# The statistics of the norms between the blocks of the projections, in a two-model kernel on one core

## The chip, the cores and the metric

The kernel runs on one NeuronCore of a Trainium2 chip. The metric is the time of one execution on the device in microseconds (us), the median of several runs. The profile is that of one execution.

## What is computed

Two small models run one after the other on 256 tokens of 1024 channels. The first has two layers (a convolution with retention, then an S5 mixer), each followed by a feed-forward part. The second has a Mamba-2 layer and a sliding-window attention layer, each followed by a gated embedding. What matters here is that every residual is followed by a norm over the 1024 channels of each token, and that the next projection needs the normed values:

```python
def _rmsnorm(x, g):
    xf = x.astype(jnp.float32)
    y = xf * lax.rsqrt(jnp.mean(xf * xf, axis=-1, keepdims=True) + EPS)
    return (y * g.astype(jnp.float32)).astype(x.dtype)
...
        x = x + gate_m * mix
        h = _rmsnorm(x, norm_g[layer, 1]) * (1.0 + scale_f) + shift_f
        x = x + gate_f * (jnp.square(jax.nn.relu(h @ w_fc1[layer])) @ w_fc2[layer])
...
        h = h + mamba2_mixer(...)
        g = jax.nn.sigmoid((rms_norm(h, norm_w) @ gate_w).astype(jnp.float32))
```

## The kernel before

All activations lie transposed: `xT` is 8 tiles of 128 channels by 256 tokens, in four pairs. The channels are on the partitions, so the sum over channels is a matmul of a 128x128 matrix of ones with the squares. The engines are programmed by hand, one list of instructions each, and meet through semaphores.

**Projections.** The weights come in blocks of 1024 x 256 (1 MB each), in the order of `weight_plan`, through a ring of four slots: the sync engine (SP) sends block b once block b-4 is done (`blocks_done`). `project` (L1293) multiplies one block and fills one PSUM bank with two tiles of output; `project_deep` (L1310) does the same for an output that takes two blocks (`ssm_out`) or four (`fc2`). From `glu` on, the phases in `SPLIT_LO` are split: the weights are taken apart into a high part (ScalarE, ACT, L811, in `round_to`) and a low part (VectorE, DVE, L1889, or POOL, L758), the activations too, and each product is three matmuls (L1278, L1280, L1282). The others are plain fp32 matmuls (L1285). `w_high` has two slots, so the rounding of a block waits for the block two before it.

**Residuals.** DVE adds each finished unit of output to its pair of tiles of `xT` and raises `x_ready` (L1949, for the glu L2269 and L2273, in the second model L2459, for the embedding L2472 and L2474). The version numbers in the calls count the residuals: pair p of version v is ready at 4v + p + 1.

**Norms.** There are nine, 0 to 8. For norm i, `norm_squares` on ACT (L847) loads the table for logarithm and exponential (`log_and_exp`, L843), and squares each pair once `x_ready` says so (L854). `norm_stats` on the tensor engine (PE, L1356) multiplies the eight tiles of squares with the ones into the bank `STAT` (L1363), waiting for each pair (`sq_ready`). `norm_rstd` on ACT (L857) makes the reciprocal root by `lnv` (L861) and `rstd` (L862), and then DVE scales the tiles to `hT` (L1940, L2279, L2303, L2320, L2328). On both ACT and PE this stands as one piece behind the last block of the projection that leads to the residual. The squares lie in `sq`, for norms 3 and 7 in `big`.

**Where the norms stand.** Norm 1 follows `w_out` (four blocks, each followed on PE by one `modulation`, whose weights `ada_w` POOL loads as slots come free). Norm 2 follows `fc2_0` (four units of four blocks, with S5 tables built between units); before it ACT and DVE compute the rotation tables `rot_cos` and `rot_sin`. Norm 3 follows `glu` (eight blocks: a Sigmoid on ACT after each even one, product and residual on DVE after each odd one). Norm 4 follows `fc2_1`; norm 5 is taken of norm 4's output. Norm 6 follows `ssm_out`, norm 8 `attn_out`; in `embedding`, PE first does `ple_proj` (L1767, 32 records) and then the norm, and then the four blocks of `ple_gate`. Norm 7 follows `ple_gate_0`, whose units each go through a Sigmoid on ACT (L1156), a product and a residual on DVE. Behind it come `kv` (plain) and `q`.

The S5 parameters and the first blocks of `fc1_0` go out on SP's queue behind each other, in the middle of `w_out` (L680 to L699), and so the first `w_fc` block is sent only when these are out.

## Time and profile before

| what | value |
|---|---|
| time, median of 3 runs | 1404.34 us (1403.9 to 1406.63) |
| profiled execution | 1400.26 us, of it 1398.5 us span |
| PE busy | 1208.0 us, 86% |
| VectorE busy | 784.0 us, 56% |
| ScalarE busy | 518.7 us, 37% |
| GpSimd busy | 164.5 us, 12% |
| mean granted clock of PE | 0.92 |

The span runs from the first to the last instruction of the core. Each fp32 matmul stands in the trace as two records, each with a weight load of its own (PEld). Matmuls are pipelined, so the duration of one record is longer than its pitch to the next.

### The profile page before, as it was taken

The page shows a single profiled execution, that of the slowest core. Times are in us where ns is not written, and L with a number is a line of the kernel's source. Part 1 is how long each engine was busy: PE and PEld are TensorE (multiplying, and loading weights), DVE is VectorE, ACT ScalarE, POOL GpSimd, SP SyncE. Part 2 cuts the span into 40 slices and gives each one's busy share as a digit, 9 for nine tenths or more (in the row PEclk, how much of TensorE's full clock was granted, in tenths as well). Part 3 has the DMA queues.
Part 4 walks back from the last instruction along what each step waited for, and adds up shares of the span by engine and source line. Part 5 has one row for each costly group of instructions (what it writes and reads, how often), then busy time and mean ns, then how long its engine had stood idle before and what let it go on. Part 6 is the DMA issues. An engine that isn't in the chain of part 4 may idle for free.

```text
span 1398.5 us, 21667 instructions
## 1 busy us (share of the span) xinstructions
PE 1208.0 (86%) x9250; PEld 1070.8 (77%) x9250; DVE 784.0 (56%) x1328; ACT 518.7 (37%) x857; POOL 164.5 (12%) x129
## 2 busy tenths in 40 slices
PE   5899888879979998658999999788798799887797
PEld 3688566668868887357899999788786698776697
DVE  1177312875554466775566543489776445467545
ACT  2112312211210006424455534434465535357634
POOL 0111100100000000010000000156454100041000
PEclk8999989989989998868899999889998799998899
DMA  9977659658866883899455556234332054342141
GB/s 294 354 250 242 212 125 264 208 191 279 315 228 216 150 289 114 288 248 137 136 179 184 183 192 194 65 103 135 112 105 91 31 190 142 94 131 78 61 136 45
DMA packets 203204, 244.36 MB, mean 175 GB/s; under 512 B 27173, under 2 KB 187557, under 8 KB 198885
## 3 DMA queue, kind: packets, MB, share of 16 engines
q1 hardware_dynamic: 187528, 182.24, 42.8%
q0 software_dynamic: 11280, 42.78, 10.3%
q10 hardware_dynamic: 4300, 17.96, 3.3%
q8 instruction: 73, 1.20, 0.4%
q14 instruction: 23, 0.18, 0.0%
HBM read 224.16 MB, written 18.81 MB: 174 GB/s over the span
## 4 chain that ended last, share of the span: by engine, by line
PE 65%; DVE 17%; DMA 6%; ACT 5%; SPq 3%; issue 3%; ACTq 0%; POOL 0%; DVEq 0%
PE ps L1285 17%; PE ps L1278 10%; PE ps L1280 10%; PE ps L1282 10%; PE ps L1333 2%; DVE ada_w L2353 2%; PE ps L1363 2%; PE ps L1306 2%; DMA ring<-in_w_glu_b 1%; DMA ada_w<-in_ada_w 1%; SPq L684 1%; PE ps L1699 1%; PE ps L1767 1%; DVE ring_rounded L1889 1%; DMA more<-in_ada_w 1%
## 5 line engine op out<-in xcount | busy, mean ns | idle before, releaser
L1278 PE MATMUL ps<-sq_rounded,w_high_rounded 128*128 128x256 f32 x960 | 283.6, 295 | 27.4 <-DVE ring_rounded L1889 8.8
L1282 PE MATMUL ps<-sq_rounded,ring_rounded 128*128 128x256 f32 x960 | 276.4, 288 | 0.0
L1280 PE MATMUL ps<-hT_rounded,w_high_rounded 128*128 128x256 f32 x832 | 239.0, 287 | 0.0
L1889 DVE TENSOR_TENSOR ring_rounded<-ring,w_high_rounded 128x1024 fp32r<-128x1024 f32 x152 | 186.6, 1270 | 88.2 <-ACT w_high_rounded L811 88.1
L1278 PEld LDWEIGHTS ps<-sq_rounded,w_high_rounded 128*128 128x128 f32 x960 | 190.1, 198 | 37.9 <-issue 31.3
L811 ACT ACTIVATE w_high_rounded<-ring 128x1024 fp32r<-128x1024 f32 x176 | 175.9, 1049 | 101.4 <-PE ps L1282 95.0
L1285 PE MATMUL ps<-hT,ring 128*128 128x256 f32 x832 | 188.3, 385 | 5.9 <-ACT hT L876 3.2
L1282 PEld LDWEIGHTS ps<-sq_rounded,ring_rounded 128*128 128x128 f32 x960 | 189.4, 197 | 0.0
L1285 PEld LDWEIGHTS ps<-hT,ring 128*128 128x128 f32 x832 | 157.7, 192 | 34.6 <-issue 13.3
L1280 PEld LDWEIGHTS ps<-hT_rounded,w_high_rounded 128*128 128x128 f32 x832 | 164.2, 197 | 0.3
L1278 PE MATMUL ps<-more_rounded,w_high_rounded 128*128 128x256 f32 x448 | 126.0, 281 | 1.6 <-issue 1.4
L1282 PE MATMUL ps<-more_rounded,ring_rounded 128*128 128x256 f32 x448 | 125.4, 280 | 0.0
L1285 PE MATMUL ps<-big,ring 128*128 128x256 f32 x512 | 112.1, 381 | 0.0
L1285 PEld LDWEIGHTS ps<-big,ring 128*128 128x128 f32 x512 | 97.6, 191 | 14.0 <-issue 0.8
L1280 PE MATMUL ps<-big_rounded,w_high_rounded 128*128 128x256 f32 x384 | 107.5, 280 | 0.0
L758 POOL TENSOR_TENSOR ring_rounded<-ring,w_high_rounded 128x1024 fp32r<-128x1024 f32 x24 | 60.1, 2526 | 298.8 <-ACT w_high_rounded L811 298.8
L1278 PEld LDWEIGHTS ps<-more_rounded,w_high_rounded 128*128 128x128 f32 x448 | 84.8, 189 | 2.0 <-issue 2.0
L1282 PEld LDWEIGHTS ps<-more_rounded,ring_rounded 128*128 128x128 f32 x448 | 84.6, 189 | 0.0
L944 ACT ACTIVATE big<-ps 128x512 f32<-128x512 f32 x32 | 19.1, 598 | 146.5 <-PE ps L1285 103.1
L1280 PEld LDWEIGHTS ps<-big_rounded,w_high_rounded 128*128 128x128 f32 x384 | 72.7, 189 | 0.1
L883 ACT ACTIVATE ada_more<-ps 128x256 f32<-128x256 f32 x40 | 15.4, 384 | 137.9 <-PE ps L1333 137.8
L2353 DVE SCALAR_TENSOR_TENSOR ada_w<-ada_w,cols 128x256 f32<-128x256 f32 x72 | 63.6, 949 | 0.0
(377 smaller groups left out, 1829.1 us busy)
## 6 DMA issues: line engine op xcount, KB each, us to landing
ring<-in_w_fc SPq DMA_DIRECT2D x64, 1024.0 KB, 5.5
ada_w<-in_ada_w POOLq DMA_DIRECT2D x27, 1024.0 KB, 7.7
ring<-in_ssm_in_w SPq DMA_DIRECT2D x20, 1024.0 KB, 5.3
ada_more<-in_ada_w POOLq DMA_DIRECT2D x13, 1024.0 KB, 7.7
ring<-in_w_in SPq DMA_DIRECT2D x12, 1024.0 KB, 8.1
we_dram<-we_t ACTq DMA_DIRECT2D x8, 1024.0 KB, 5.5
ca_dram<-more ACTq DMA_DIRECT2D x8, 1024.0 KB, 8.0
ring<-we_dram SPq DMA_DIRECT2D x8, 1024.0 KB, 4.9
```

What stands on the lines that cost most here:

```text
L758: nc.gpsimd.tensor_tensor(rounded(w), w, w_high[:, split_place[b] % 2, ks], ALU.subtract).then_inc(w_low_gpsimd, 1)
L811: nc.scalar.activation(w_high[:, c % 2, ks], ring[:, b % RING, ks], ACT.Copy)\
L944: nc.scalar.activation(hid[:, 2 * n:2 * n + 2], unit(phase, n), ACT.Relu).then_inc(hid_relu, 1)
L1278: nc.tensor.matmul(out, high[:, k, columns], x_high, start=start, stop=False, skip_group_check=True)
L1280: nc.tensor.matmul(out, high[:, k, columns], x_low, start=False, stop=False, skip_group_check=True)
L1282: last = nc.tensor.matmul(out, low[:, k, columns], x_high, start=False, stop=stop, skip_group_check=True)
L1285: last = nc.tensor.matmul(out, w[:, k, columns], x, start=start, stop=stop, skip_group_check=True)
L1306: last = nc.tensor.matmul(ps[:, i], lhs[:, k, P * i:P * i + P], w[:, k], start=(k == 0), stop=(k == KB - 1))
L1333: last = nc.tensor.matmul(out[j:j + COPIES], c_act[:, k:k + 1].to_broadcast([P, COPIES]), w[:, k], start=(k < 4), stop=(k >= 4), skip_grou ...
L1363: last = nc.tensor.matmul(STAT[:, 0:T], ones, squares(i)[:, k], start=(k == 0), stop=(k == DT - 1))
L1889: nc.vector.tensor_tensor(rounded(w), w, w_high[:, c % 2, ks], ALU.subtract)\
L2353: ins = nc.vector.scalar_tensor_tensor(out=dst, in0=src[:, i, tap:tap + T], scalar=w, in1=dst, op0=ALU.mult, op1=ALU.add)
```

## The change

The squares of a pair of tiles and the ones-matmuls of that pair become pieces of their own (`pair_squared`, `last_squared`, `pair_stats`), and for norms 1, 2, 3, 4, 6, 7 and 8 the pieces of the first three pairs are put ahead into the projection. On PE: in `w_out` pair 0 behind block 2 and pair 1 behind block 3; in `fc2_0` pairs 0 to 2 ahead of the last block; in `glu` behind blocks 3, 5 and 7; in `fc2_1` and `ssm_out` pair n-1 ahead of the last block of unit n; in `ple_gate_0` pair n-1 behind block n; in `attn_out` behind blocks 2 and 3, and pair 2 behind these. The last pair stays where the norm was, with the table load before it on ACT. Norms 0 and 5 are as before. Nothing of the arithmetic changes, apart from matmuls of other banks standing between those of one sum.

```diff
-            def norm_squares(i, version):
+            def pair_squared(i, version, p):
+
+                act.wait_ge(x_ready, 4 * version + p + 1)
+                if p == 0 and i > 0:
+                    act.wait_ge(stat_ready, i)
+                nc.scalar.activation(squares(i)[:, 2 * p:2 * p + 2], xT[:, 2 * p:2 * p + 2], ACT.Square)\
+                    .then_inc(sq_ready, 1)
+
+            def last_squared(i, version):
 
                 log_and_exp()
...
+                pair_squared(i, version, 3)
...
             for p in range(4):
                 modulation_row(24 + p)
-            norm_stats(1, 1)
+                if p:
+                    pair_squared(1, 1, p - 1)
+            last_squared(1, 1)
+            norm_rstd(1)
...
             act.wait_ge(k_stored, 64 * 8)
+            for p in range(3):
+                pair_squared(2, 2, p)
...
                 nc.scalar.activation(glu_gate, ps, ACT.Sigmoid).then_inc(glu_sig, 1)
+                if n:
+                    pair_squared(3, 3, n - 1)
...
-            round_to(first_block["xbc"] + 1)
-
+            for p in range(3):
+                round_to(first_block["fc2_1"] + 4 * p + 7)
+                pair_squared(4, 4, p)
             act.wait_ge(small_here, 16 * 6)
             nc.scalar.activation(rounded(dt_w_high), dt_w, ACT.Copy).then_inc(dt_w_rounded, 1)
-            norm_stats(4, 4)
+            round_to(first_block["xbc"] + 1)
+            last_squared(4, 4)
+            norm_rstd(4)
...
             def embedding(layer, norm, version):
+                for p in range(3):
+                    round_to(first_block["attn_out"] + p + 2 if layer else first_block["ssm_out"] + 2 * p + 4)
+                    pair_squared(norm, version, p)
                 round_to(first_block[f"ple_gate_{layer}"] + 1)
-                norm_squares(norm, version)
+                last_squared(norm, version)
...
                     nc.scalar.activation(ple_gate[:, n % 2].rearrange("p (k n) -> p k n", k=2), ps, ACT.Sigmoid)\
                         .then_inc(ple_sig, 1)
+                    if layer == 0 and n:
+                        pair_squared(7, 7, n - 1)
...
-            def project_deep(phase, n, kblocks, x, arrived=None):
+            def project_deep(phase, n, kblocks, x, arrived=None, between=None):
...
                 for kb in range(kblocks):
+                    if between and kb == kblocks - 1:
+                        between()
...
+            def pair_stats(i, p):
+
+                if i > 0 and p == 0:
+                    pe.wait_ge(rstd_ready, i)
+                pe.wait_ge(sq_ready, 4 * i + p + 1)
+                for k in (2 * p, 2 * p + 1):
+                    last = nc.tensor.matmul(STAT[:, 0:T], ones, squares(i)[:, k], start=(k == 0), stop=(k == DT - 1),
+                                            skip_group_check=True)
+                if p == 3:
+                    last.then_inc(stat_ready, 1)
...
             for n in range(4):
                 project("w_out", n, (mixT,), mix_arrived if n == 0 else None)
+                if n >= 2:
+                    pair_stats(1, n - 2)
                 modulation(24 + n)
-            norm_stats(1)
+            pair_stats(1, 2)
+            pair_stats(1, 3)
...
+                project_deep("fc2_0", n, 4, (hid,), lambda k: pe.wait_ge(hid_ready, k // 2 + 1) if k % 2 == 0 else None,
+                             (lambda: [pair_stats(2, p) for p in range(3)]) if n == 3 else None)
...
-            norm_stats(2)
+            pair_stats(2, 3)
...
                 project("glu", n, (sq, mixT), split_arrived("glu", 2) if n == 0 else None)
-            norm_stats(3)
+                if n in (3, 5, 7):
+                    pair_stats(3, (n - 3) // 2)
+            pair_stats(3, 3)
...
-                project_deep("fc2_1", n, 4, (hid_high, hid), split_arrived("fc2_1", 2))
+                project_deep("fc2_1", n, 4, (hid_high, hid), split_arrived("fc2_1", 2),
+                             (lambda: pair_stats(4, n - 1)) if n else None)
...
-                project_deep("ssm_out", n, 2, (y_high, xs), split_arrived("ssm_out"))
+                project_deep("ssm_out", n, 2, (y_high, xs), split_arrived("ssm_out"),
+                             (lambda: pair_stats(6, n - 1)) if n else None)
...
-                norm_stats(norm)
+                pair_stats(norm, 3)
                 for n in range(4):
                     project(f"ple_gate_{layer}", n, (sq, hT),
                             split_arrived(f"ple_gate_{layer}") if n == 0 else None)
+                    if layer == 0 and n >= 1:
+                        pair_stats(7, n - 1)
...
-            norm_stats(7)
+            pair_stats(7, 3)
...
                 project("attn_out", n, (att_high, mixT), split_arrived("attn_out") if n == 0 else None)
+                if n >= 2:
+                    pair_stats(8, n - 2)
+            pair_stats(8, 2)
             embedding(1, 8)
```

## Rows read from the trace of the kernel before

**Rows 1.** The page, busy us, share of the span, instructions.

```profile
PE 1208.0 (86%) x9250; PEld 1070.8 (77%) x9250; DVE 784.0 (56%) x1328; ACT 518.7 (37%) x857; POOL 164.5 (12%) x129
```

**Rows 2.** The page, the chain that ended last, by engine.

```profile
PE 65%; DVE 17%; DMA 6%; ACT 5%; SPq 3%; issue 3%; ACTq 0%; POOL 0%; DVEq 0%
```

**Rows 3.** The statistics' source line: duration in ns (min/median/max), first and last start.

```profile
L1363 PE MATMUL ps<-sq,const x112: 378/379/634, 14.1 to 1363.6; 128*128 128x256 f32 x112
```

**Rows 4.** Timeline of PE behind q's block: start us, us, instruction, idle before.

```profile
1229.35 1.13 PE L1786 MATMUL ps<-ada_w,const 128*128 128x256 f32 x4 [1.18 <-ACT big L1172]
...
1230.44 0.28 PE L1280 MATMUL ps<-hT_rounded,w_high_rounded 128*128 128x256 f32 x1
```

**Rows 5.** PE's waits in 796 to 880 us, then the timeline at norm 4.

```profile
PE ps L1650 <- DVE we_t L2299: 0.9, 1, 0.9
...
875.35 3.62 PE L1363 MATMUL ps<-sq,const 128*128 128x256 f32 x16
...
875.55 0.88 DVE L1949 SCALAR_TENSOR_TENSOR xT<-ps,mods,xT 128x256 f32<-128x256 f32 x2 [7.69 <-PE ps L1282]
...
879.00 0.47 ACT L861 ACTIVATE lnv<-ps,const 128x256 f32<-128x256 f32 x1 [1.91 <-PE ps L1363]
...
879.41 0.29 DVE L2299 COPY we_t<-we_t 128x256 f32<-128x256 f32 x1
```

**Rows 6.** Timeline of glu and norm 3.

```profile
661.55 0.35 PE L1278 MATMUL ps<-sq_rounded,w_high_rounded 128*128 128x256 f32 x1 [2.92 <-DVE ring_rounded L1889]
...
685.59 3.65 PE L1363 MATMUL ps<-big,const 128*128 128x256 f32 x16
...
687.43 0.63 ACT L854 ACTIVATE big<-xT 128x512 f32<-128x512 f32 x1 [1.76 <-DVE xT L2273]
```

**Rows 7.** Timeline at the end of fc2_0.

```profile
533.70 1.28 ACT L1004 ACT_TABLE_LOAD   x1 [17.62 <-DVE ada_w L2050]
...
534.70 8.37 PE L1285 MATMUL ps<-big,ring 128*128 128x256 f32 x38
...
545.47 0.88 DVE L1949 SCALAR_TENSOR_TENSOR xT<-ps,mods,xT 128x256 f32<-128x256 f32 x2
```

**Rows 8.** Timeline of w_out and norm 1; the last row is of the chain.

```profile
183.09 9.60 PE L1285 MATMUL ps<-mixT,ring 128*128 128x256 f32 x32 [2.93 <-ACT mixT L940]
...
219.68 0.88 POOL L736 DMA_DIRECT2D ada_w<-in_ada_w  x1 [7.56 <-PE ps L1333]
...
221.95 5.38 PE L1363 MATMUL ps<-sq,const 128*128 128x256 f32 x16 [2.60 <-ACT sq L854]
...
229.97 7.14 PE L1285 MATMUL ps<-hT,ring 128*128 128x256 f32 x32 [2.64 <-DMA ring<-in_w_fc]
...
222.92 6.96 DMA ring<-in_w_fc
```

**Rows 9.** Timeline of ple_gate_0 and norm 7.

```profile
1194.96 0.60 ACT L1156 ACTIVATE ada_w<-ps 128x512 f32<-128x512 f32 x1 [5.00 <-PE ps L1282]
...
1198.76 2.19 ACT L854 ACTIVATE big<-xT 128x512 f32<-128x512 f32 x4
...
1206.07 0.47 ACT L861 ACTIVATE lnv<-ps,const 128x256 f32<-128x256 f32 x1 [5.13 <-PE ps L1363]
```

**Rows 10.** The chain behind ple_proj, norm 6: start us, us, what.

```profile
1163.82 3.47 PE ps L1363 x16
```

**Rows 11.** Stretches: us, busy (records) of PE, PEld, DVE, ACT, POOL; PEclk, DMA, GB/s.

```profile
183.00:186.00 3.00, 2.91 (x7) 2.40 (x8) 0.00 (x0) 1.14 (x3) 0.00 (x0) 0.50 0.02 5
...
1170.00:1173.00 3.00, 2.86 (x13) 2.33 (x13) 3.00 (x9) 1.67 (x4) 0.00 (x0) 0.68 0.00 0
1173.00:1178.00 5.00, 5.00 (x38) 5.00 (x38) 3.57 (x6) 3.60 (x4) 0.00 (x0) 0.85 0.01 3
...
1199.50:1206.00 6.50, 6.47 (x16) 4.88 (x16) 0.00 (x0) 1.45 (x3) 0.00 (x0) 0.56 0.01 5
...
1207.70:1215.00 7.30, 7.30 (x34) 6.44 (x35) 7.30 (x20) 2.88 (x7) 0.00 (x0) 1.00 0.00 0
```

More of the change, by code:

```diff
@@ L864, in norm_stats @@
             def norm_stats(i, version):
-                norm_squares(i, version)
+                log_and_exp()
+                for p in range(4):
+                    pair_squared(i, version, p)
                 norm_rstd(i)
@@ L1007, in _ @@
             nc.scalar.activation(rot_cos, rot_cos, ACT.Sin, scale=0.5).then_inc(rot_fun, 1)
-            norm_stats(2, 2)
+            last_squared(2, 2)
+            norm_rstd(2)
             shift(2, 1, SHIFT_M)
@@ L1354, in modulation @@
                 last.then_inc(ada_parts, 1)
-            def norm_stats(i):
-                if i > 0:
-                    pe.wait_ge(rstd_ready, i)
-                for k in range(DT):
-                    if k % 2 == 0:
-                        pe.wait_ge(sq_ready, 4 * i + k // 2 + 1)
-                    last = nc.tensor.matmul(STAT[:, 0:T], ones, squares(i)[:, k], start=(k == 0), stop=(k == DT - 1))
-                last.then_inc(stat_ready, 1)
+            def pair_stats(i, p):
[7 more added lines that the diff above has]
+                    last.then_inc(stat_ready, 1)
+            def norm_stats(i):
+                for p in range(4):
+                    pair_stats(i, p)
             pe.wait_ge(const_here, 16)
```

15 lines of the change are left out of this document (5 added, 10 removed).

## The prediction

> **What bounds the kernel now.** I read the page first. TensorE (PE) is busy 86% of the span [rows 1]. The chain that ended last runs 65% through PE and 17% through VectorE (DVE) [rows 2]. So the question for every added or moved PE instruction is whether PE was waiting where it lands. I then asked for the source line of the statistics matmuls: the 112 records on `sq` are seven of the nine norms with sixteen each, two records for each fp32 matmul [rows 3]; norms 3 and 7 keep their squares in `big`. A pair of tiles is four records. Then the timeline around each of the eight norms that follow a residual, and the waits of PE in between.
>
> The reader should see two kinds of place. Where a norm follows a projection directly (norms 1 to 4 and 7), the statistics of the first three pairs run while PE waits for the last residual and the last squares. They can be free there. Where `ple_proj` lies between (norms 6 and 8), PE has no gap, and all sixteen records lie on the path, 3.47 us [rows 10].
>
> **Prices.** In a dense stream four records take 3.47 / 4 = 0.87 us. Between fp32 work and a split block the hand-over costs a little more: four such records begin at 1229.35, and the second matmul of the block behind them at 1230.44. Less one split pitch of 0.12 that is 0.97 us [rows 4]. A pair that starts alone lasts 1.13 us to its end [rows 4]. One square of a pair is 0.63 us, four in a row take 2.19, so ACT starts the next instruction 0.52 after one; a table load is 1.28 [rows 6, 7, 9]. I take 0.97 for a pair put between or into split blocks, 0.87 between plain fp32 blocks. Everything moved is the same count of squares and matmuls; no DMA is added.
>
> **Norm 4 (fc2_1), the clearest.** Three pairs go ahead of the last blocks of units 1, 2 and 3. Between 796 and 880 us PE has one wait, 0.9 us, and it lies behind the statistics; the sixteen blocks run end to end [rows 5]. So 3 x 0.97 = +2.9. What it frees: the statistics start at 875.35 with their block's end and are over when `lnv` starts at 879.00. The last residual (875.55, 0.88) and the last square (0.63) would let the last pair start at 877.1 and end at 878.3. That is 0.7 earlier, but DVE has its angles until 879.41 + 0.29 = 879.70 against 879.96 today, so only 0.26 comes back [rows 5]. Net +2.65.
>
> **Norm 3 (glu).** The pair behind block 3 falls in a wait of 2.92 us for the next weights [rows 6]: nothing. The pair behind block 5 costs 0.97. The pair behind block 7 runs where it ran before. At the end the fourth square is over at 687.43 + 0.63 = 688.06, and the first twelve records, from 685.59, are over at 685.59 + 12 x 0.22 = 688.2. Only 0.1 was waiting for PE [rows 6]. Net +0.97.
>
> **Norm 2 (fc2_0).** 3 x 0.87 = 2.6 is put ahead of the last block, whose end moves from 543.07 (534.70 + 8.37) to 545.7. The last residual starts at 545.47, because DVE turns rotation tables until then [rows 7]. Cover: 2.4. Net +0.2, and +2.6 if that cover were gone. The three squares move to where ScalarE (ACT) was idle 17.62 us [rows 7]: nothing.
>
> **Norm 1 (w_out).** Two pairs between blocks, 2 x 0.87 = 1.74, delay the end of the projection. But PE waits 2.64 us until 229.97 for the first `w_fc` block, sent at 222.92 and landed 6.96 later [rows 8]. Its releaser is that DMA, so `hT` was there before. POOL's load at 219.68 marks the end of the last modulation on PE, about 219.4. With the change: 219.4 + 1.74 = 221.1, copies and a square to 222.3, table load to 223.5, square to 224.2, pair 3 to about 225.3, that is 2.0 ahead of today's 227.33. So 1.74 is covered and nothing is gained, the DMA decides. One DMA moves: the `ada_w` load that POOL sends at 219.68, released by PE, goes 1.74 later and shares the engines with `w_fc` [rows 8]. Bounds 0 and 1.74; I take 0.5, as it is one load of those under way.
>
> **Norm 7 (ple_gate_0).** This is where the change adds a wait. The pair n-1 is squared behind the Sigmoid of unit n, which follows the end of block n, yet PE wants it right behind block n, before block n+1. Queued behind the PE wait are the whole next block and then the DVE products of its unit. From a block's end ACT takes the Sigmoid (0.60, the next instruction 0.52 after its start) and the square of 0.63, so PE waits 1.2, then runs 0.97: 2.2 for n=1 and n=2, +4.3 in all [rows 9]. At the end: today, from the last Sigmoid (1194.96) to `lnv` (1206.07) are 11.11 us: rounding and table load, four squares from 1198.76, sixteen records on a slow clock (0.56 in the stretch) [rows 9, 11]. After: last square starts at +3.80 + 0.52, ends at 4.95, pair 3 ends at 6.1 on the full clock, about 6.7 on the low one. 11.11 - 6.7 = 4.4 back (5.0 at best). Net -0.1, bounds -0.7 and +0.1.
>
> **Norms 6 and 8 (ssm_out, attn_out).** The twelve records leave the tail behind `ple_proj`, -2.6 [rows 10], and are put between dense split blocks. Norm 6: 3 x 0.97 = 2.9, net +0.3. Norm 8: 0.97 + 2 x 0.87 = 2.7, net +0.1. The squares wait for nothing there: ACT is through a block's rounding before PE is through that block.
>
> Without the clock: 2.65 + 0.97 + 0.2 + 0.5 - 0.1 + 0.3 + 0.1 = +4.6 us.
>
> **The clock.** The statistics also kept PE busy ahead of a projection. After norm 1 (PE idle 2.64) the first block takes 7.14 us; the same count of records after an idle of 2.93, on a granted clock of 0.50 (the 1.2 GHz level), takes 9.60 [rows 8, 11]. After norm 7 the sixteen slow records bring the clock back, and the kv project runs at 1.00 [rows 11]. With the change PE is idle from 225.3 to 229.97, 4.6 us, at norm 1. At norm 7 it has only two bursts of a microsecond in some 8. I expect the low level in both blocks. A spell costs as in 1170 to 1178: 3 x 0.32 + 5 x 0.15 = 1.7 us [rows 11]. Lower bound 0, upper 2.5 (9.60 - 7.14). I take 1.7 twice, +3.4. Norms 3, 4, 6 and 8 have a gap of 2.7 us before and after alike; 0, with up to 1.7 more each for norms 3 and 4, where PE now also pauses ahead of the last pair.
> By the Trainium skill ("TensorE: Matmul & The Clock Gate", Part 1, What's actually happening) the throttled state is the default and activity releases it, which speaks against taking work out of the gaps. The trace agrees as far as 9.60 against 7.14 goes.
>
> **Sum.** 4.6 + 3.4 = +8.0 us. The profiled execution has a span of 1398.5 and 1400.26 us in all; it lies 4.1 under the median 1404.34 of the runs. Added to the median: 1412.3.
>
> **Rivals.**
> (a) Only the matmuls count, the clock stays as it is: +4.6, 1408.9. For it: norm 6's block starts at the full level after 2.7 idle, and falls later. Against it: rows 11.
> (b) The Squares under Sigmoid's tables need a load each way, 2 x 1.28. At norm 7 this lies on the path twice, +5.1; in glu partly: +13 to +15, 1419. The trace shows Square only behind the log-and-exp table. 
> (c) The other side, faster. In today's trace the low level spoils the first blocks after norms 3, 5, 6 and 8 (after 6: 1.7 us [rows 11]). If the moved gaps meet the clock's switches otherwise and four such spells are left out (-6.8), with norm 1 and 7 warm, 4.6 becomes -2.2: 1402. It decides from three spells saved. Nothing in the profile promises it.
> (d) Same: two spells saved with (a), +1.2, or PE's waits in ways I don't see give back what is added.
>
> **How the numbers follow.** My forecast 0.58 (its own range 1409 to 1416), (a) 0.19, (b) 0.05, (c) 0.07, (d) 0.11. A measurement here tells 0.2%, 2.8 us. Slower by more: the forecast, (b), and nearly all of (a) (4.6 is above 2.8): 0.80. Same 0.13, faster 0.07. Range: low end at 1406, (a) with its low bounds (norm 1 DMA 0, norm 7 -0.7: +3.5) less a spell of 1.7. High end 1418: 8.0, DMA 1.2 more, two spells 3.4 more, 0.8 for norm 1's block at 9.60.
>
> **What would show it.** In the profile after: statistics still 144 records; PE busy sum nearly unchanged in records; fc2_1 from first to last block 2.9 longer, and `lnv` behind it only 0.7 nearer to the end of the block. Waits of about 1.2 us of PE on the squares (`big`, ACT), twice inside ple_gate_0. Kv's first project and fc1_0's first project near 9 us rather than 7.1. No table load inside glu or ple_gate_0. Wrong it would be if PE lost no time where pairs are put in (pitch of the blocks 5.60 unchanged), if kv's first block stayed warm, or if clock spells elsewhere moved by several.

## The result and the profile after

The changed kernel takes 1413.74 us (median of 14 runs, 1406.87 to 1418.37), the kernel before, run beside it, 1403.2 us (14 runs, 1397.52 to 1408.54). The ratio is 1.0071 with a 95% interval of 1.005 to 1.0092: 10.5 us slower (by the interval 7.0 to 12.9), where +8.0 was forecast. Its profiled execution took 1413.13 us, with a span of 1411.3 us. The page shows the same work (9250 PE records) [rows 1], at a mean granted clock of 0.916 where the kernel before had 0.920:

```profile
PE 1212.0 (86%) x9250; PEld 1075.1 (76%) x9250; DVE 783.6 (56%) x1328; ACT 518.1 (37%) x857; POOL 165.8 (12%) x129
```

The statistics are now line L1387, still 144 PE records, 112 on `sq` [rows 3] and 32 on `big`. From the query of that source line:

```profile
L1387 PE MATMUL ps<-sq,const x112: 377/379/763, 14.3 to 1375.1; 128*128 128x256 f32 x112
```

**Norm 4.** The timeline of DVE shows the last three residuals of fc2_1. Then come PE's last pair, ACT's `lnv`, and PE's sixteen records of norm 5:

```profile
834.92 0.88 DVE L1992 SCALAR_TENSOR_TENSOR xT<-ps,mods,xT 128x256 f32<-128x256 f32 x2 [2.96 <-PE ps L1305]
858.18 0.88 DVE L1992 SCALAR_TENSOR_TENSOR xT<-ps,mods,xT 128x256 f32<-128x256 f32 x2 [2.95 <-PE ps L1305]
881.44 0.88 DVE L1992 SCALAR_TENSOR_TENSOR xT<-ps,mods,xT 128x256 f32<-128x256 f32 x2 [8.55 <-PE ps L1305]
...
883.03 1.13 PE L1387 MATMUL ps<-sq,const 128*128 128x256 f32 x4 [1.63 <-ACT sq L852]
...
884.20 0.47 ACT L864 ACTIVATE lnv<-ps,const 128x256 f32<-128x256 f32 x1 [1.22 <-PE ps L1387]
...
889.25 6.11 PE L1387 MATMUL ps<-sq,const 128*128 128x256 f32 x16 [2.44 <-ACT sq L852]
```

The last row answers to this one of the kernel before:

```profile
884.04 5.38 PE L1363 MATMUL ps<-sq,const 128*128 128x256 f32 x16 [3.13 <-ACT sq L854]
```

The last two units take 858.18 - 834.92 = 23.26 us each; in the kernel before, a unit of four blocks took 22.40 (it ends at 875.55, [rows 5]). So a pair costs 0.87. From the last residual to `lnv` are 2.76 us, where [rows 5] have 3.45: 0.69 nearer. From `lnv` to norm 5's first record are about 5.04 us in both kernels (884.20 to 889.25, and 879.00 to 884.04), so all of the 0.69 reaches norm 5.

**Norm 1.** PE's last two pairs, its wait and fc1_0's first block, the transfer that it waited for (from the chain), and the stretches behind them (columns as in [rows 11]); they answer to [rows 8]:

```profile
221.76 1.13 PE L1387 MATMUL ps<-sq,const 128*128 128x256 f32 x4 [1.08 <-ACT sq L852]
223.70 1.13 PE L1387 MATMUL ps<-sq,const 128*128 128x256 f32 x4 [0.81 <-ACT sq L852]
231.00 9.30 PE L1308 MATMUL ps<-hT,ring 128*128 128x256 f32 x32 [6.17 <-DMA ring<-in_w_fc]
...
222.96 7.95 DMA ring<-in_w_fc
```

```profile
228.00:232.00 4.00, 1.00 (x3) 0.85 (x4) 1.15 (x3) 1.71 (x5) 0.00 (x0) 0.57 1.10 352
232.00:236.00 4.00, 4.00 (x12) 3.24 (x11) 0.00 (x0) 0.00 (x0) 0.00 (x0) 0.58 1.10 348
236.00:240.00 4.00, 4.00 (x20) 3.51 (x20) 0.00 (x0) 0.00 (x0) 0.00 (x0) 1.00 0.73 230
```

The weights landed 7.95 us after they were sent (6.96 before), PE was idle 6.17 us, and until 236 the mean granted clock was 0.57 and 0.58, so mostly the 1.2 GHz level: the block took 9.30 us, not 7.14.

**Norm 7.** PE's pairs inside and behind ple_gate_0, and kv's first block; they answer to [rows 9]:

```profile
1192.19 1.10 PE L1387 MATMUL ps<-big,const 128*128 128x256 f32 x4 [1.30 <-ACT big L852]
1200.10 1.13 PE L1387 MATMUL ps<-big,const 128*128 128x256 f32 x4 [1.20 <-ACT big L852]
1208.09 1.13 PE L1387 MATMUL ps<-big,const 128*128 128x256 f32 x4 [1.20 <-ACT big L852]
1211.92 2.07 PE L1387 MATMUL ps<-big,const 128*128 128x256 f32 x4 [2.70 <-ACT big L852]
1215.62 8.52 PE L1308 MATMUL ps<-mixT,ring 128*128 128x256 f32 x32 [1.62 <-DVE mixT L2363]
```

kv's first block takes 8.52 us here. In the kernel before it is this row:

```profile
1207.66 7.14 PE L1285 MATMUL ps<-mixT,ring 128*128 128x256 f32 x32 [1.62 <-DVE mixT L2320]
```

ACT's Sigmoids of units 2 and 3 start 2.40 and 2.39 us late on their pitch (8.00 us instead of 5.60). No table load stands between the Sigmoids and the Squares of ple_gate_0: ACT's timeline shows one Square directly behind its Sigmoid, and the next load only ahead of the last Square:

```profile
1206.92 0.60 ACT L1176 ACTIVATE ada_w<-ps 128x512 f32<-128x512 f32 x1 [6.88 <-PE ps L1305]
1207.42 0.62 ACT L852 ACTIVATE big<-xT 128x512 f32<-128x512 f32 x1
1207.94 1.99 ACT L811 ACTIVATE w_high_rounded<-ring 128x1024 fp32r<-128x1024 f32 x2
1209.95 1.28 ACT L843 ACT_TABLE_LOAD   x1
1211.24 0.63 ACT L852 ACTIVATE big<-xT 128x512 f32<-128x512 f32 x1
```

**Norm 6.** PE and ACT behind ssm_out; they answer to [rows 10]:

```profile
1165.76 7.07 PE L1805 MATMUL ps<-s_c,ring 128*128 128x256 f32 x32
1172.66 1.03 PE L1387 MATMUL ps<-sq,const 128*128 128x256 f32 x4
...
1172.86 2.06 ACT L1169 ACTIVATE more<-ps 128x512 f32<-128x512 f32 x4 [5.55 <-PE ps L1805]
1174.79 0.50 ACT L864 ACTIVATE lnv<-ps,const 128x256 f32<-128x256 f32 x1
```

Here is a row that the prediction had no term for. The last pair is over at 1173.7, but `lnv` stands in ACT's queue behind four copies of `ple_proj`'s products and starts at 1174.79. In the kernel before the same four copies ran under the sixteen statistics records, which lasted longer (3.47 us, [rows 10]):

```profile
1163.86 2.06 ACT L1149 ACTIVATE more<-ps 128x512 f32<-128x512 f32 x4 [5.55 <-PE ps L1767]
```

### The profile page after: what moved, and what is told of

The parts are those of the page before. It is cut to its first block, busy times and chain, and to the rows that moved or that the text cites. A ratio compares the mean times of both kernels' runs of the same rounds, so it can differ in the third digit from the quotient of the medians.

```text
span 1411.3 us, 21666 instructions
## 1 busy us (share of the span) xinstructions
PE 1212.0 (86%) x9250; PEld 1075.1 (76%) x9250; DVE 783.6 (56%) x1328; ACT 518.1 (37%) x857; POOL 165.8 (12%) x129
## 4 chain that ended last, share of the span: by engine, by line
PE 65%; DVE 17%; DMA 6%; ACT 5%; SPq 3%; issue 3%; POOL 1%; ACTq 0%; DVEq 0%
PE ps L1308 18%; PE ps L1301 11%; PE ps L1305 10%; PE ps L1303 10%; DVE ada_w L2396 2%; PE ps L1358 2%; PE ps L1387 2%; PE ps L1329 1%; DMA ca_dram<-more 1%; DMA ring<-in_w_glu_b 1%; DMA ada_w<-in_ada_w 1%; SPq L684 1%; PE ps L1736 1%; PE ps L1805 1%; DMA more<-in_ada_w 1%
## 5 line engine op out<-in xcount | busy, mean ns | idle before, releaser
L736 POOL DMA_DIRECT2D ada_w<-in_ada_w x27 | 24.2, 895 | 299.1 <-PE ps L1358 256.8
```

What stands on the lines that cost most here:

```text
L736: pool.dma_start(ada_slots[slot], dram["ada_w"][layer, :, piece * NB:(piece + 1) * NB] .rearrange("(k p) n -> p k n", p=P)).then_inc(ada_h ...
```

## The experiments

Spans of single executions differ by several us between runs of one kernel, at places that no edit touches. I therefore read each effect twice: from the ratio of whole times, and from the length of its own stage in the profiled execution. The stages are **S1** from the first residual of w_out to the end of fc1_0's first block (first ReLU), **S3** from the third to the fourth residual of glu, **S4** from the first ReLU of fc1_1 to `lnv` 4, **S6** from the first residual of ssm_out to `lnv` 6, **S7** from `lnv` 6 to ACT's first read of kv's first block, and **S8** from the first residual of attn_out to `lnv` 8. **KV** is from `lnv` 6 to the end of kv's first block on PE. **Far** is a stretch that no edit touches, from `lnv` 5 to the first residual of ssm_out.

The expectations call the end of S7 the end of kv's block, which it is only where that block is slow. Where it takes 7.1 us, ACT is still rounding `hT` when the block is over, and reads it 0.5 to 0.7 us later:

```profile
1215.48 0.58 ACT L1171 ACTIVATE ada_w<-ps 128x512 f32<-128x512 f32 x1
...
1224.17 0.60 ACT L1194 ACTIVATE ada_w<-ps 128x512 f32<-128x512 f32 x1 [0.64 <-PE ps L1308]
```

The first row is of the kernel before, with the block over at 1214.80 and no idle time ahead of the read; the second is of the changed kernel, where ACT waited for PE. PE meanwhile goes on with kv's second block, so what a form costs PE at norm 7 is read from KV. S7 makes the difference between a fast and a slow block 0.5 to 0.7 too small.

| kernel | ratio (95%) | S1 | S3 | S4 | Far | S6 | S7 | KV | S8 |
|---|---|---|---|---|---|---|---|---|---|
| before | 1 | 44.36 | 11.20 | 177.05 | 233.89 | 43.96 | 48.17 | 47.49 | 27.32 |
| after | 1.0071 (1.005 to 1.0092) | 47.95 | 12.07 | 180.12 | 234.38 | 45.02 | 49.38 | 49.35 | 28.22 |
| m1 | 1.0062 (1.0038 to 1.0086) | 45.85 | 12.06 | 182.46 | 233.64 | 45.18 | 51.44 | 51.40 | 28.33 |
| m7 | 1.0038 (1.0019 to 1.0057) | 47.65 | 12.06 | 178.96 | 238.11 | 45.02 | 47.57 | 46.89 | 28.22 |
| m34 | 1.008 (1.0054 to 1.0106) | 47.94 | 11.20 | 178.70 | 237.63 | 45.01 | 49.50 | 49.46 | 28.33 |
| m68 | 1.0044 (1.0025 to 1.0062) | 47.52 | 12.06 | 178.95 | 238.10 | 43.96 | 49.98 | 49.95 | 27.16 |
| warm | 1.0066 (1.0041 to 1.009) | 45.32 | 12.06 | 178.96 | 233.80 | 45.08 | 47.73 | 47.19 | 28.33 |
| copies | 1.0054 (1.0034 to 1.0075) | 47.83 | 12.06 | 180.13 | 238.09 | 43.95 | 49.91 | 49.87 | 27.16 |
| lag7 | 1.0047 (1.0025 to 1.0068) | 47.88 | 12.06 | 178.94 | 237.60 | 45.01 | 45.58 | 45.54 | 28.22 |
| late1 | 1.007 (1.0043 to 1.0097) | 46.95 | 12.06 | 178.95 | 238.09 | 45.02 | 49.50 | 49.46 | 28.33 |
| late7 | 0.9954 (0.9929 to 0.9978) | 44.04 | 11.52 | 178.71 | 238.25 | 44.28 | 45.44 | 45.40 | 27.16 |
| warmall | 0.9984 (0.9962 to 1.0006) | 50.89 | 11.20 | 177.05 | 234.73 | 44.28 | 47.85 | 47.17 | 27.32 |
| best | 0.9959 (0.9937 to 0.9981) | 43.67 | 11.20 | 177.06 | 237.82 | 44.28 | 43.03 | 42.50 | 27.32 |
| bestall | 0.9945 (0.9925 to 0.9966) | 43.95 | 11.19 | 178.72 | 237.97 | 43.96 | 42.82 | 42.28 | 27.16 |

The rows from after to late1 are the changed kernel and edits of it; the last four are edits of the kernel before. Each ratio is against the kernel before on the same chip.

### m1: norm 1 put back

```diff
-                if n >= 2:
-                    pair_stats(1, n - 2)
                 modulation(24 + n)
-            pair_stats(1, 2)
-            pair_stats(1, 3)
+            norm_stats(1)
```

ACT's squares went back likewise.

> The changed kernel with norm 1 put back (all four squares and all statistics behind w_out). Theory: two pairs between the w_out blocks and a colder clock cost 3.5 us at the end of fc1_0's first block in the trace (240.33 against 237.15 with a shift of -0.33 ahead of them). So the run should be 2 to 3.5 us below the changed kernel, and in its profile fc1_0's first block should start near 230.0 and take near 7.1 us instead of 9.30. Rival 1 (DMA decides, matmuls and clock cost nothing there): the block starts at 230 to 231 and takes 9.3 again, time within 1 us of the changed kernel. Rival 2 (clock spells only move about): the block is fast, but a later one becomes slow, and the end gains under 1 us.

Measured: 1409.73 us, ratio 1.0062. PE's wait and the block:

```profile
229.01 8.62 PE L1305 MATMUL ps<-hT,ring 128*128 128x256 f32 x32 [2.66 <-DMA ring<-in_w_fc]
```

S1 gives 2.1 us back. The start is again 37.19 us behind the first residual, as in the kernel before (37.18), so that part of the theory holds. But the expected -2 to -3.5 us also rested on a fast block, and the block takes 8.62 us here and 7.14 in the kernel before, after the same idle (2.66 and 2.64): the 7.14 was not to be had for certain by putting norm 1 back. By whole time the gain, 0.0009, can't be told from nothing.

### m7: norm 7 put back

```diff
-                    if layer == 0 and n:
-                        pair_squared(7, 7, n - 1)
...
-                    if layer == 0 and n >= 1:
-                        pair_stats(7, n - 1)
...
-            pair_stats(7, 3)
+            norm_stats(7)
```

> The changed kernel with norm 7 put back (its four squares and sixteen records behind ple_gate_0). Theory: the two stalls (+2.40 and +2.39) and the pair behind the last block go, 4.0 us in front of lnv come back to the other side, and kv's first block is fast again (1.4 us). Sum -4.8 + 4.0 - 1.4 = -2.2 us, range -1.5 to -3: no wait of PE on big inside ple_gate_0, blocks 1, 2 and 3 at their pitch, 11.1 us from the last Sigmoid to lnv, kv's first block near 7.1 us. Rival (the stalls are hidden by something later, such as the rounding or the DMA of the next blocks): time within 0.5 us of the changed kernel. Rival (the pairs pay for themselves): slower than the changed kernel.

Measured: 1406.44 us, ratio 1.0038, 0.0033 below the changed kernel's. The Sigmoids are back at a pitch of 5.60, and kv's first block is over 8.73 us behind `lnv`, as in the kernel before (10.11 in the changed kernel). KV is 46.89 against 49.35: the stage gives 2.5, the whole time some 4.6, and the latter's interval holds the former. Both rivals fall.

### m34: norms 3 and 4 put back

```diff
-                if n in (3, 5, 7):
-                    pair_stats(3, (n - 3) // 2)
-            pair_stats(3, 3)
+            norm_stats(3)
...
-                project_deep("fc2_1", n, 4, (hid_high, hid), split_arrived("fc2_1", 2),
-                             (lambda: pair_stats(4, n - 1)) if n else None)
+                project_deep("fc2_1", n, 4, (hid_high, hid), split_arrived("fc2_1", 2))
```

`pair_stats(4, 3)` became `norm_stats(4)`, and ACT's squares went back likewise.

> The changed kernel with norms 3 and 4 put back (statistics all behind glu and behind fc2_1). Theory: the three pairs in fc2_1 cost 0.87 each and give 0.7 back at the block, of which DVE's angles leave little; the pair behind block 5 of glu costs 0.87. Sum 2.6 + 0.9 = 3.5 us less at lnv of norm 5. By the shifts of the two traces the part from norm 3's lnv (+3.87) to norm 5's lnv (+5.93) also holds a slower pace of fc1_1 (5.653 us for a block instead of 5.600) and one cold window less. Forecast -2.5 to -3.5 us against the changed kernel, fc2_1 at 5.60 from block to block. Rival (only the clock's windows moved, the pairs fill time in which PE waits at the end of fc2_1): 0 to -1 us.

Measured: 1412.05 us, ratio 1.008: no gain in the whole time, where -2.5 to -3.5 was expected. The stages say why this is not the refutation that it looks. S3 falls by 0.86. S4 is 178.70 against 180.12, but it comes in steps. With the three pairs it is 178.96 in five runs (m7, m68, warm, lag7, late1; 178.94 to 178.96), without them 177.05 in three (before, warmall, best): the pairs cost 1.90. Over that lies a second effect: in some executions most blocks of fc1_1 and fc2_1 take 5.653 us instead of 5.600, and in m1 5.760, with PE gapless and PEclk at 1.00 in all of them. At 5.653 it adds 1.2 to 1.7 (after, copies: 180.1; m34, late7, bestall: 178.7), in m1 3.5. It falls on kernels with and without the change. So the expected 2.6 + 0.9 less what comes back is there, 2.8 in all, and a measurement with an interval of 3.6 us on each side did not show it.

### m68: norms 6 and 8 put back

```diff
-                project_deep("ssm_out", n, 2, (y_high, xs), split_arrived("ssm_out"),
-                             (lambda: pair_stats(6, n - 1)) if n else None)
+                project_deep("ssm_out", n, 2, (y_high, xs), split_arrived("ssm_out"))
...
-                pair_stats(norm, 3)
+                norm_stats(norm)
```

The pairs in attn_out and ACT's squares went back likewise.

> The changed kernel with norms 6 and 8 put back (all squares and statistics behind ple_proj). Prediction before the result: -0.4 us (0.3 and 0.1). Theory after the result: ScalarE's four copies of ple_proj were hidden behind sixteen records, with four records they end last, so the sixteen records cost less than they seem and putting them back brings 1.06 + 0.3 at norm 6 and as much at norm 8: -2 to -2.7 us against the changed kernel. In its profile the statistics end last ahead of lnv 6 and lnv 8, and ple_proj's end to lnv is 3.46 us again. Rival (matmuls at the end cost what they cost in between): within 0.5 us.

Measured: 1408.46 us, ratio 1.0044, 0.0027 below the changed kernel. S6 is 43.96 (45.02), S8 27.16 (28.22): 1.06 at each, 2.1 in all. The prediction had 0.3 and 0.1.

### copies: ACT's copies of ple_proj released unit by unit

```diff
-                    ps = unit(f"ple_proj_{layer}", n)
+                    if n < 3:
+                        act.wait_ge(p_psum, 2 + 3 * layer + n + 1)
+                        ps = pair(bank_of(first_unit[f"ple_proj_{layer}"] + n))
+                    else:
+                        ps = unit(f"ple_proj_{layer}", n)
...
+                    if n < 3:
+                        last.then_inc(p_psum, 1)
                 last.then_inc(blocks_done, 1)
```

> The changed kernel in which ScalarE's first three copies of ple_proj are released by their own unit instead of by the end of the whole block. Theory: the copies (2.06 us from ple_proj's end in the changed kernel) hold back lnv 6 and lnv 8, where the statistics are over about 0.9 us behind ple_proj. With three of them earlier, lnv starts 0.9 to 1.1 us behind ple_proj's end instead of 1.93: -1.0 at each of both norms, -2.0 in all, and PE (not ACT) ends last ahead of lnv. Rival (lnv waits for something else, such as hn_ready or the split of the weights): no change at these places.

Measured: 1408.26 us, ratio 1.0054. ACT's timeline ahead of `lnv` 6:

```profile
1173.52 0.60 ACT L1173 ACTIVATE more<-ps 128x512 f32<-128x512 f32 x1 [1.13 <-PE ps L1809]
1175.24 0.60 ACT L1173 ACTIVATE more<-ps 128x512 f32<-128x512 f32 x1 [1.13 <-PE ps L1809]
1176.97 0.60 ACT L1173 ACTIVATE more<-ps 128x512 f32<-128x512 f32 x1 [1.13 <-PE ps L1809]
1177.83 0.47 ACT L864 ACTIVATE lnv<-ps,const 128x256 f32<-128x256 f32 x1 [0.27 <-PE ps L1391]
```

Now only the last copy lies behind ple_proj, and `lnv` waits 0.27 us for PE. S6 is 43.95 and S8 27.16: with the pairs in the stream and the copies early the stages are exactly as long as those of m68, with everything behind. That settles these two norms: moving matmuls inside a gapless PE queue gives and costs nothing, and the 1.06 each was the copies.

### warm: the changed kernel, TensorE kept busy at norms 1 and 7

```diff
+            def keep_busy(count, bank=1):
+                for j in range(count):
+                    nc.tensor.matmul(MISC[bank][:, 0:P], ones, ones, start=True, stop=True, skip_group_check=True)
...
             pair_stats(1, 3)
+            keep_busy(24)
...
+            keep_busy(10)
             pair_stats(7, 3)
+            keep_busy(9)
```

> The changed kernel with extra matmuls (a constant by itself, into a PSUM bank that nobody reads; results unused) that fill the idle time of TensorE: 24 behind the last pair of norm 1, ahead of fc1_0's first block, and 10 ahead and 9 behind the last pair of norm 7. One of them takes about 0.22 us on the full clock and 0.43 on the low level. Clock theory: PE was idle 6.17 us ahead of fc1_0 and the block took 9.30 (7.14 in the kernel before); kept busy, it takes 7.1 to 7.5, and kv's first block gains 1.4. So the stretch from the first residual of w_out to the end of fc1_0's first block falls from 47.9 to 45.7 to 46 us, and the one from lnv 6 to the end of kv's first block from 49.4 to 48: in all -3.5 us. Rival (the first block is slow for another reason, such as weights or activations that still arrive, or the low level comes whatever PE does): the block stays near 9.3 us. Rival 2: the extra matmuls themselves run on the low level at norm 7, take 4 us there and delay the statistics: up to +2.

Measured: 1409.02 us, ratio 1.0066. fc1_0's first block, and the stretches that answer to those of the changed kernel:

```profile
230.19 7.14 PE L1308 MATMUL ps<-hT,ring 128*128 128x256 f32 x32 [0.34 <-issue]
```

```profile
228.00:232.00 4.00, 3.66 (x26) 3.29 (x25) 0.81 (x3) 1.38 (x4) 0.00 (x0) 1.00 1.10 348
232.00:236.00 4.00, 4.00 (x20) 3.54 (x19) 0.00 (x0) 0.00 (x0) 0.00 (x0) 1.00 1.10 348
```

The same block with the same data takes 7.14 us instead of 9.30. S1 falls by 2.6, KV by 2.2, to 47.19. The cause of the long first blocks is the clock, and what decides is whether PE worked ahead of them. Over all runs the first block of fc1_0 lasted 7.14 us in the three runs with filling (warm, best, bestall) and in two where PE had been idle 2.6 us (late7, before), 8.62 in a third of those (m1), and 9.3 to 9.9 in all eight where PE had been idle 5.4 to 6.9 us. By whole time the gain is 0.0005, 0.7 us, where -3.5 was expected: each of the two ratios has an interval of some 3 us either way, so the whole times neither show the stages' gain nor rule it out.

By the Trainium skill ("TensorE: Matmul & The Clock Gate", Part 1, What's actually happening) the throttled state is the default and activity lifts it. By that rule, the pair of runs agrees: the same block at PEclk 0.57 and 0.58 against 1.00.

### lag7: norm 7's pairs one block later

```diff
-                    if layer == 0 and n >= 1:
-                        pair_stats(7, n - 1)
+                    if layer == 0 and n >= 2:
+                        pair_stats(7, n - 2)
...
+            pair_stats(7, 2)
             pair_stats(7, 3)
```

> The changed kernel with norm 7's pair n-2, not n-1, behind block n (n = 2, 3), and the pairs 2 and 3 behind the last block. The squares stay where they are. Theory: a pair between blocks costs its four matmuls (0.87) and no wait; the shift over ple_gate_0 falls from 4.79 at the last Sigmoid to 0.87 (one pair ahead of block 3), the second pair lies in the gap behind it, and lnv comes 6.2 to 7.1 us behind the last Sigmoid. Against the changed kernel -3.9 us and 0.0 to 0.9 more from a last pair on the full clock. Rival (the stall was not the wait on the squares but a cost of changing between fp32 and split matmuls): 2.2 to 2.4 us for the one pair ahead of block 3, gain only 2.4.

Measured: 1407.81 us, ratio 1.0047. PE inside and behind ple_gate_0:

```profile
1200.71 1.03 PE L1387 MATMUL ps<-big,const 128*128 128x256 f32 x4
1207.17 1.02 PE L1387 MATMUL ps<-big,const 128*128 128x256 f32 x4
1208.54 1.13 PE L1387 MATMUL ps<-big,const 128*128 128x256 f32 x4 [0.34 <-ACT big L852]
1212.37 1.61 PE L1387 MATMUL ps<-big,const 128*128 128x256 f32 x4 [2.70 <-ACT big L852]
```

The first two pairs have no idle time before them. From the first to the last Sigmoid are 17.67 us (16.80 before, 21.64 after): 0.87 for the pair ahead of block 3 and nothing else. So of the 2.40 of each stall 0.87 were the pair and 1.5 the wait with what it drags along. The rival, a dear change between fp32 and split matmuls, falls. KV is 45.54, 3.8 below the changed kernel and 1.9 below the kernel before. In the whole time the gain on the changed kernel is 0.0024, 3.4 us, near the 3.9 expected.

### late1: norm 1's squares early, its statistics behind

```diff
-                if n >= 2:
-                    pair_stats(1, n - 2)
                 modulation(24 + n)
-            pair_stats(1, 2)
-            pair_stats(1, 3)
+            norm_stats(1)
```

> The changed kernel with norm 1's statistics all behind the last modulation of w_out; its squares stay in the stream. Nothing then lies between w_out's blocks, and the load that POOL sends behind that modulation goes out as early as in the kernel before. Theory (the two pairs between the blocks delay that load by 1.74, so that it shares the engines with fc1_0's first weights): the block starts 37.2 us behind w_out's first residual as in the kernel before and in m1 (38.6 in the changed kernel, 37.9 in m7's run). Clock: statistics now end about 224.5 on the changed kernel's time, as there, so PE is idle as long and the block still takes about 9.3 us: -0.7 to -1.4 against the changed kernel. Rival (the start of the block follows only from when the weights were sent): start at 38 to 38.6, no change.

Measured: 1410.61 us, ratio 1.007.

```profile
220.11 1.13 PE L1387 MATMUL ps<-sq,const 128*128 128x256 f32 x4 [0.24 <-ACT sq L852]
228.12 9.32 PE L1308 MATMUL ps<-hT,ring 128*128 128x256 f32 x32 [6.88 <-DMA ring<-in_w_fc]
...
220.76 7.27 DMA ring<-in_w_fc
```

The block starts 37.59 us behind the first residual. With the pairs between the blocks it was 37.86 to 38.61 (seven runs, mean 38.1), in the kernel before and in m1 37.18 and 37.19. So half of the 0.9 goes by this reading. The transfer itself says more: it took 7.95 to 8.08 us in the six runs with the pairs in which PE waited for it (after, m7, m34, m68, copies, lag7), where POOL's load had gone out 1.1 to 2.0 us ahead of it; 6.96 and 6.97 us in the kernel before and m1, and 7.27 here, where the load had gone out 3.2 to 3.3 us ahead. That the two share the engines is the likely reason for the difference; what is shown is that the transfer is about 1.0 longer when the load goes out late. The statistics are over earlier still, PE is idle 6.88 us, and the block takes 9.32. So the two costs of norm 1 come apart: about 1 from the transfer, about 2.2 from a clock that fell while PE waited.

In late7, best and bestall, which have norm 1's statistics as in the kernel before, PE waited for `hT` and not for the weights, and the block started 36.5 to 36.9 us behind the first residual. Against the mean of these three with before and m1 (36.9) the pairs cost 1.2, not 0.9.

### late7: the kernel before, with only norm 7's squares early

```diff
                         .then_inc(ple_sig, 1)
+                    if layer == 0 and n:
+                        pair_squares(7, 7, n - 1, n)
...
-            norm_stats(7, 7)
+            norm_squares(7, 7, 3)
+            norm_rstd(7)
```

`pair_squares(i, version, first, end)` is the loop of `norm_squares` over the pairs first to end - 1. The statistics stay behind the last block.

> The kernel before with one thing of the change: norm 7's first three squares follow the Sigmoids of units 1, 2 and 3, but all of its statistics stay behind ple_gate_0's last block, so TensorE never waits between blocks. Theory: no stalls (they cost 4.8), and the lnv still starts about 7.1 us behind the last Sigmoid instead of 11.1: -4.0 us against the kernel before, at most +0.3 from the clock as the pairs 0 and 1 run on the full clock: 48.2 us from lnv 6 to the end of kv's first block become 44.2 to 45.8. Rival 1 (norm 7's gain was only there because PE had done two pairs before): lnv comes 1.7 to 2 us later than that, gain 2. Rival 2 (clock): kv's first block goes from 7.1 to near 9.3 us and takes back 2 of the 4.

Measured: 1395.48 us, ratio 0.9954 (0.9929 to 0.9978): faster than the kernel before. PE behind ple_gate_0:

```profile
1200.81 2.75 PE L1369 MATMUL ps<-big,const 128*128 128x256 f32 x12
1206.01 1.13 PE L1369 MATMUL ps<-big,const 128*128 128x256 f32 x4 [2.45 <-ACT big L857]
1208.76 9.92 PE L1291 MATMUL ps<-mixT,ring 128*128 128x256 f32 x32 [1.62 <-DVE mixT L2326]
```

Three pairs run while PE would wait anyway, and `lnv` starts 6.17 us behind the last Sigmoid instead of 11.11: -4.9. Then rival 2 takes its share: kv's first block, at PEclk 0.50 in 1208 to 1212, takes 9.92 us, where it was 7.14. KV is 45.40, 2.1 below the kernel before (47.49).

### warmall: the kernel before, TensorE kept busy at norms 3, 5, 6 and 8

```diff
             norm_stats(3)
+            keep_busy(9, 2)
...
             norm_stats(5)
+            keep_busy(9, 2)
...
                 norm_stats(norm)
+                keep_busy(9, 2)
```

> The kernel before with nine extra matmuls (results unused, about 0.22 us each) behind the statistics of norms 3, 5, 6 and 8, in the 2.7 us in which TensorE waits for the normed tiles. Clock theory: the low level in the first blocks behind these norms costs about 1.7 us each where it falls; kept busy, some of it goes: -2 to -6 us. Rival (the chip gives the low level at its own times, whatever these 2 us of work do): within 1 us, or +0.5 to +1.7 at places where the extra matmuls themselves meet the low level and end after the tiles are there.

Measured: 1399.5 us, ratio 0.9984 (0.9962 to 1.0006). From `lnv` 3 to the end of fc1_1's first block are 10.90 us, and 12.67 in the kernel before; but five runs without any filling have 10.89 to 10.93 too (after, m7, m68, late1, late7). From `lnv` 6 to the first Sigmoid are 10.47 us, 10.85 in the kernel before, and 10.49 in the changed kernel, without filling. Nothing certain at any of the four: inconclusive. S1 was 50.89 in its profile, with the first `w_fc` block sent and landing late at a place that it doesn't touch (the block starts 41.06 us behind the first residual).

### best and bestall: late7 with TensorE kept busy

best is late7 with this; bestall has warmall's lines as well.

```diff
             norm_stats(1)
+            keep_busy(9)
...
-            norm_stats(7)
+            norm_stats(7, between=lambda: keep_busy(9))
+            keep_busy(9)
```

`between` is called ahead of the last pair.

> The kernel before, with norm 7's first three squares in the stream and all its statistics behind the last block of ple_gate_0 (as in the run late7), and with extra matmuls (a constant by itself, results unused, 0.22 us each on the full clock): nine behind the statistics of norm 1, nine ahead of norm 7's last pair and nine behind it. Theory: late7's gain stays (ratio 0.9954) and kv's first block, which fell to the low level there, takes 7.1 us instead of 9.2: lnv 6 to the end of kv's first block 43.3 us (45.4 in late7, 48.2 in the kernel before), -4.9 at that place. Whole time -6 to -9 us against the kernel before, ratio 0.9935 to 0.996. Rival: late7's lower time was mostly spread between runs (its stage accounts for only 2.7 us at the end of kv's block), and the ratio comes out at 0.9965 to 0.998.

> The same as the run best, and nine extra matmuls behind the statistics of norms 3, 5, 6 and 8 as well. Theory: these four places gain 0 to 1.7 us each, only where the low level would have fallen into the first block; with warmall at ratio 0.9984 about -1 to -3 us against best. Rival: nothing there (the spells fall elsewhere), within 1 us of best.

Measured: best 1396.31 us, ratio 0.9959 (0.9937 to 0.9981); bestall 1394.3 us, ratio 0.9945 (0.9925 to 0.9966). PE behind ple_gate_0 in best:

```profile
1193.92 2.75 PE L1375 MATMUL ps<-big,const 128*128 128x256 f32 x12
1196.51 2.17 PE L1364 MATMUL ps<-const 128*128 128x128 f32 x18
1199.12 1.13 PE L1375 MATMUL ps<-big,const 128*128 128x256 f32 x4 [0.44 <-ACT big L857]
1200.08 2.17 PE L1364 MATMUL ps<-const 128*128 128x128 f32 x18
1202.09 7.07 PE L1291 MATMUL ps<-mixT,ring 128*128 128x256 f32 x32
```

kv's first block is back at 7.07 us, and S7 is 43.03 (expected 43.3); KV is 42.50, 5.0 below the kernel before. The stage shows the filling's gain plainly (KV 2.9 below late7). The whole times don't: best's ratio is no lower than late7's, and the three intervals overlap, so which of late7, best and bestall is fastest is not settled. All three beat both kernels. late7's 0.0046 is 6.5 us and its interval reaches down to 3.1, while its stage accounts for 2.1. Where the rest comes from stays open; best gained 5.7 us, close to what its two stages add up to (5.0 in KV, 0.7 in S1).

## Why the prediction was right, and where its steps missed

The direction, the size of the time and its main mechanism, that pairs in a gapless PE stream cost what they last and get back less, held: +10.5 us measured, +8.0 forecast, inside the range. Norms 6 and 8 were each short by almost a us, for one missing term; norm 7 was short by 1.1, norm 1 by about as much, and norm 4 was 0.75 too dear. Norm 4's error hid part of the others. By stages (with the spread over the runs that share the form):

| step | predicted | measured |
|---|---|---|
| norm 1, matmuls and DMA | +0.5 | +0.9 to +1.2 |
| norm 1, clock | +1.7 | +2.1 to +2.5 |
| norm 2 | +0.2 | not to be told (under 1) |
| norm 3 | +0.97 | +0.87 |
| norm 4 | +2.65 | +1.90 |
| norm 6 | +0.3 | +1.06 |
| norm 7 with its clock | -0.1 + 1.7 | +2.7 |
| norm 8 | +0.1 | +1.06 |
| sum | +8.0 | +10.6 to +11.3 |

**Price of a pair.** I took 0.97 in a split stream, from a hand-over of another kind of matmul [rows 4]. It is 0.87 there as well: 0.87 at each of the three places of fc2_1, at glu, and at ssm_out.

**Norm 4.** The three pairs cost 2.6, not 2.9, and 0.69 came back, not 0.26. The `lnv` was 0.7 nearer as worked out; I had then let DVE's angles take most of it away. They do hold DVE's scaling back (1.31 us behind `lnv`, 0.96 in the kernel before), but the way to norm 5 goes over ACT: two table loads and the angles' sines stand there between `lnv` and the squares, and norm 5's first record comes 5.04 us behind `lnv` in all fourteen executions. The path was the step that was wrong. So the cost is +1.90 up to norm 5's statistics as well. These themselves take 5.1 to 6.7 us, in either form, which makes `lnv` 4 to `lnv` 5 vary from 10.22 to 11.79 us.

**Norm 3.** As predicted: the pair behind block 3 is free, the one behind block 5 costs.

**Norm 2.** The three pairs lie ahead of the last block (twelve records, 2.75 us, from 538.78 on), and the last residual, which waited for DVE in the kernel before [rows 7], now waits for PE:

```profile
548.56 0.88 DVE L1992 SCALAR_TENSOR_TENSOR xT<-ps,mods,xT 128x256 f32<-128x256 f32 x2 [1.37 <-PE ps L1308]
```

It waits for PE in all nine executions with the pairs and for DVE in all five without them, which fits a cover of 2.4 used up. The cost is lost in the spread: from fc1_0's first ReLU to `lnv` 2 are 311.08 us before and 310.98 after, and 309.6 to 312.6 over all runs.

**Norm 1.** The transfer decided, as said. I gave the moved load 0.5 of 1.74; the start of the block says 0.9 to 1.2, the transfer by itself 1.0. The clock step was right in kind, and its idle time was longer than the 4.6 us that I had worked out (6.17, as the last pair ended half a us earlier than I had it and the weights landed a us later). The six runs with norm 1 as changed and no filling have a block of 9.68 us on average; against 7.14 that is 2.5 more, against the mean of before, late7 and m1 (7.63) 2.1.

**Norm 7.** The two stalls came within 0.2 us of their size (2.40 and 2.39; 2.2 predicted), and 4.0 came back instead of 4.4, as the last pair ran on the low level (2.07 us instead of 1.13). The cold block of kv was there: 8.52 to 9.45 us in the six runs with the stalls and no filling, mean 8.97; it was 7.14 or 7.15 in the three with norm 7 as before and 7.07 when filled. KV has mean 49.92 in those six and 47.18 in the three (before, m7, warmall): +2.7, predicted +1.6. The stalls gave 0.5 of the 1.1 between them, the smaller gain at the end 0.4, the block 0.1.

**Norms 6 and 8, a step that failed.** "The twelve records leave the tail behind ple_proj, -2.6." Only 1.54 could leave, because under those records lay ACT's four copies of 2.06 us, which come ahead of `lnv` in ACT's queue. The term that I should have had is the next-longest thing that ends behind ple_proj. The runs m68 and copies show it from both sides: S6 is 43.96 and 43.95, S8 27.16 in both.

**The rivals.** (a) Only the matmuls count: falls, by warm at norm 1 and norm 7. (b) Table loads: falls, the trace has none between a Sigmoid and the Square behind it. (c) and (d) spells saved elsewhere: spells do move from execution to execution, by several us, but for both kernels alike. The profiled pair shows one saved (fc1_1's first block, 12.67 to 10.93 from `lnv`), yet it is also short in late7, which has nothing of the change there. It was luck of one execution.

## What to carry to other kernels

Split "start the side work earlier" into its parts: early squares on an idle engine cost nothing here (late7), while early matmuls on the busy engine cost their full length wherever it has no gap. The best placing at norm 7 was squares in the stream and statistics in the gap behind it. Before you book a saving at the end of a stage, ask what else ends there: remove the longest thing, and the second-longest sets the gain. When you empty a gap ahead of a long block of matmuls, reckon with a slow first block. Some extra matmuls in the gap made that block as fast as before and shortened the stages by 2.2 to 2.9 us; a gain in whole time was not shown.

## What the runs showed of the hardware that was not expected

**Spells of the low clock move by themselves.** The stretch Far, which no edit touches, took 233.6 to 234.7 us in five executions and 237.6 to 238.3 in nine. The granted clock differs inside it; the first row is of the changed kernel, the second of m7, about the same place. The same 33.08 us of busy time hold 238 records at a clock of 0.91 and 207 at 0.79:

```profile
1000.00:1040.00 40.00, 33.08 (x238) 28.70 (x238) 27.29 (x52) 23.27 (x27) 16.02 (x10) 0.91 0.27 81
```

```profile
1001.00:1041.00 40.00, 33.08 (x207) 28.44 (x206) 24.18 (x49) 21.41 (x25) 15.97 (x10) 0.79 0.26 79
```

A difference of 4 us between two profiled spans is therefore no evidence for an edit of 2 us; its own stage is.

**Three paces of a full stream.** The split blocks of fc1_1 take 5.600 us in eight executions, 5.653 in five and 5.760 in one (m1), PE without a gap, and PEclk 1.00 in all. In the three executions that had a slower pace and the pairs of fc2_1 (after, copies, m1), it was back at 5.600 behind the first pair; without the pairs it stayed to the end of fc2_1. The cause was not tried.

**A Square behind a Sigmoid loads no table** (ple_gate_0, glu), and the load itself takes 1.28 us.
